# Seven block products instead of eight in a float32 feed-forward

**Profile.** One profiled execution on the slowest core, in us unless ns is written; L12 is line 12 of the kernel. 1 busy time (PEld: TensorE's weight loads), 2 busy tenths in 40 slices (PEclk: granted clock), 3 DMA queues, 4 the chain that ended last, 5 costly groups with the idle time before them and its releaser, 6 DMA issues.

```text
span 1984.3 us, 20889 instructions
## 1 busy us (share of the span) xinstructions
PE 1838.7 (93%) x7986; PEld 1363.2 (69%) x7986; DVE 1029.6 (52%) x2541; ACT 534.7 (27%) x1283; POOL 331.7 (17%) x347
## 2 busy tenths in 40 slices
PE   6999999999999999999999999999998787887777
PEld 5877788888887788888888878895444343443223
DVE  6995675410797322001201432347976777677755
ACT  3253221100224322110002554214222322222224
POOL 2000001000000000000000000013454444444442
PEclk9999999999999999999999999999999999999999
DMA  9714579844452254449653332739999999999997
GB/s 396 289 57 170 204 271 422 350 152 149 149 214 85 86 195 148 149 149 212 244 196 128 138 107 85 302 140 404 414 422 421 421 421 421 421 422 421 421 422 294
DMA packets 73300, 521.59 MB, mean 263 GB/s; under 512 B 8304, under 2 KB 8560, under 8 KB 12272
## 3 DMA queue, kind: packets, MB, share of 16 engines
q0 software_dynamic: 46688, 331.90, 41.8%
q1 hardware_dynamic: 26512, 188.36, 25.1%
HBM read 514.98 MB, written 5.24 MB: 262 GB/s over the span
## 4 chain that ended last, share of the span: by engine, by line
PE 70%; DMA 18%; DVE 7%; ACT 3%; issue 1%; POOL 0%; SPq 0%; DVEq 0%; ACTq 0%; POOLq 0%
PE pj L668 19%; DMA region<-in_peer_uv,small 16%; PE pj L930 10%; PE pj L945 8%; PE st L1232 7%; PE pj L880 5%; DVE region L2258 2%; PE pj L681 2%; PE pj L974 1%; PE st L1140 1%; PE pj L1200 1%; PE pj L740 1%; DMA ring<-in_ring_w 1%; DMA xT<-in_peer_uv,small 1%; PE pj L1129 1%
## 5 line engine op out<-in xcount | busy, mean ns | idle before, releaser
L1232 PE MATMUL st<-region 128*128 128x512 f32 x940 | 439.4, 616 | 101.6 <-ACT region L1629 101.6
L1232 PEld LDWEIGHTS st<-region 128*128 128x128 f32 x940 | 178.1, 196 | 342.6 <-issue 182.8
L668 PE MATMUL pj<-hT,ring 128*128 128x256 f32 x1760 | 385.0, 380 | 1.0 <-ACT region L1441 1.0
L668 PEld LDWEIGHTS pj<-hT,ring 128*128 128x128 f32 x1760 | 332.6, 190 | 47.1 <-ACT region L1441 1.8
L2258 DVE CUSTOM_DVE_ANT_0 region<-region 128x1024 f32<-128x1024 f32 x235 | 286.6, 1223 | 147.5 <-DMA region<-in_peer_uv,small 145.4
L563 POOL DMA_INDIRECT region<-in_peer_uv,small x233 | 262.5, 1126 | 366.2 <-PE st L1232 298.0
L930 PE MATMUL pj<-region,ring 128*128 128x256 f32 x1024 | 221.9, 379 | 0.9 <-DMA ring<-in_ring_w 0.9
L930 PEld LDWEIGHTS pj<-region,ring 128*128 128x128 f32 x1024 | 194.4, 190 | 28.5 <-DMA ring<-in_ring_w 1.3
L1816 DVE SCALAR_TENSOR_TENSOR region<-region,first 128x255 f32<-128x255 f32 (+19 forms) x528 | 202.6, 463 | 0.0
L1629 ACT ACTIVATE region<-ident,small 128x128 f32<-128x128 f32 x256 | 89.2, 394 | 417.7 <-DVE small L2268 417.7
L1767 DVE TENSOR_TENSOR tmp<-xT,hT 128x256 f32<-128x256 f32 x32 | 13.6, 425 | 359.4 <-ACT hT L1313 359.4
(11 more groups left out here) (417 smaller groups left out, 2053.8 us busy)
## 6 DMA issues: line engine op xcount, KB each, us to landing
ring<-in_ring_w SPq DMA_DIRECT2D x156, 1024.0 KB, 4.8
region<-in_ada_rest POOLq DMA_DIRECT2D x40, 1024.0 KB, 12.4
region<-in_ada_first SPq DMA_DIRECT2D x8, 1024.0 KB, 18.5
region<-in_wqkv SPq DMA_DIRECT2D x2, 3072.0 KB, 11.7
region<-in_wcmp POOLq DMA_DIRECT2D x2, 2048.0 KB, 9.6
bias_dram<-region POOLq DMA_DIRECT2D x1, 4096.0 KB, 45.9
region<-in_w_o POOLq DMA_DIRECT2D x4, 1024.0 KB, 7.0
region<-in_peer_uv,small POOLq DMA_INDIRECT x237, 16.8
```

Of the source, the lines that this page charges most:

```text
L668: i = nc.tensor.matmul(b[:, m, :], w[:, k, P * m:P * m + P], hT[:, k, :], start=(k == 0), stop=(k == CT - 1))
L1232: i = nc.tensor.matmul(acc[:, u % 2, 512 * hf:512 * hf + 512], diag[:, m % NDIAG, :], uv[m % NBUF][:, D + 512 * hf:D + 512 * hf + 512], st ...
```

**Starting point.**

| | before |
|---|---|
| median of three runs | 1984.75 us |
| profiled execution, its span | 1984.3 us |
| PE busy | 1838.7 us (93%), 7986 instructions |
| weight loads (PEld) busy | 1363.2 us (69%) |
| DVE busy | 1029.6 us (52%) |
| ACT busy | 534.7 us (27%) |
| DMA, mean | 263 GB/s |
| granted TensorE clock | 9 (90% or more of full speed) in all 40 slices |

**Task.**

```python
mod = (c_act @ w_ada[l] + b_ada[l])
sh_mix, sc_mix, gt_mix, sh_mlp, sc_mlp, gt_mlp = split(mod, 6)
...
h = rms_norm(x, g_pre_mlp[l]) * (1 + sc_mlp) + sh_mlp
f = jnp.square(jax.nn.relu(h @ w_ff1[l])) @ w_ff2[l]
x = x + gt_mlp * rms_norm(f, g_post_mlp[l])
```

**Change tried.** In 14 of the 16 slots of the first product and all 16 of the second, the 2x2 block product of weights and activations is done with seven products of blocks (512 x 128 by 512 x 128) instead of eight (the Winograd form of Strassen's scheme). VectorE makes the sums of weight blocks (`left_sums`, four per slot), of activation blocks (`right_sums`), and recombines the seven accumulators from PSUM. The dots of the modulation are spread over the mixers and feed-forwards of both layers; the load of `wcmp` and `wgn` comes after the last slot, and the small bias tables lie elsewhere. A slot of the second weight now holds 1024 rows by 256 columns.

```diff
+SUM_BUFS = 3
+HIDDEN_SLOTS = list(range(2, 16))
+OUT_PAIRS = 4
...
+            def seven_products(l, job, g, right, banks, first=True, last=True, early=False):
...
+                order = (1, 2, 4, 5, 6, 7, 3) if early else (1, 5, 6, 7, 2, 4, 3)
+                for p in order:
+                    if p == 4 and early:
+                        pe.wait_ge(sem("right_summed"), T_PER_LAYER * l + 1)
+                    if p == 5:
+                        pe.wait_ge(sem("left_summed"), len(SEVENS[l]) * l + n + 1)
+                    for k in range(4):
+                        i = nc.tensor.matmul(dst[p], left[p][:, k, :], right[p](k), start=(first and p in (1, 2) and k == 0), stop=(last and p in (3, 7) and k == 3))
+                    if p == 7 and last:
+                        i.then_inc(sem("bank_made"), 1)
+                i.then_inc(sem("slot_used"), 1)
...
-                wide("w_ff1", l, list(range(16)), 16 * l + 8)
...
-                    for k in range(16):
-                        kk = 16 * (j % 2) + k
-                        i = nc.tensor.matmul(b[:, 0, :], w[:, k, :], U[:, kk, :], start=(kk == 0), stop=(kk == 31))
...
+                wide("w_ff1", l, [0, 1], 16 * l + 8)
...
+                        seven_products(l, ("w_ff2", l, 4 * p + q), g, by_u, seven_banks(g), first=(q == 0), last=(q == 3))
+                pe.wait_ge(sem("seven_summed"), PER_LAYER * (l + 1) - 1)
...
+                if job is None:
+                    act.wait_ge(sem("seven_summed"), PER_LAYER * l + len(HIDDEN_SLOTS) + c // 2 + 1)
+                    if c > 1:
+                        act.wait_ge(sem("y_summed"), CT * n + c)
+                    nc.scalar.activation(y_sq if c else y_acc, y[:, c, :], ACT.Square).then_inc(sem("proj_drained"), 1)
...
+                    nc.scalar.activation(y[:, c, :], y[:, c, :], ACT.Copy, scale=mod_scale[:, l, which, c:c + 1]).then_inc(sem("y_kept"), 1)
+                    act.wait_ge(sem("y_kept"), CT * n + c + 1)
+                    nc.scalar.activation(yg_sq if c else yg_acc, y[:, c, :], ACT.Square).then_inc(sem("y_squared"), 1)
...
+            def right_sums(of, dst):
+
+                b11, b12, b21, b22 = of
+                made = count(nc.vector.tensor_tensor(dst[0], b12, b11, ALU.subtract))
+                nc.vector.tensor_tensor(dst[2], b22, b12, ALU.subtract)
...
+            def left_sums(l, n, g=None, dst=None):
...
+                    s1 = count(nc.vector.tensor_tensor(sums[:, 0], a21, a22, ALU.add))
+                    nc.vector.tensor_tensor(sums[:, 2], a11, a21, ALU.subtract)
...
+                    dve.wait_ge(sem("seven_kept"), PER_LAYER * l + g + 1)
+                    u2 = count(nc.vector.tensor_tensor(kept[:, 1, :], kept[:, 0, :], kept[:, 1, :], ALU.add))
...
+                    dve.wait_ge(sem("slot_used"), job_at[job] + 1)
+                    nc.vector.tensor_tensor(dst[:, 0, :], kept[:, 0, :], made[:, 0, :], ALU.add)
...
+                    nc.vector.tensor_tensor(sums[:, 3], a12, sums[:, 1], ALU.subtract).then_inc(sem("left_summed"), 1)
...
+                    nc.vector.tensor_tensor(dst[:, 3, :], half_sums[:, 1, :], kept[:, 2, :], ALU.add).then_inc(sem("seven_summed"), 1)
...
+                for g in range(last):
+                    j = HIDDEN_SLOTS[g]
+                    left_sums(l, g + 2, g, pair_of(U, 2 * j))
+                    if j % 2 and j > 2:
+                        hidden_sums(l, j - 3)
+                    if g < 4:
+                        ada_chunks(1)
...
-                    if l == 0:
-                        ada_chunks((2, 1, 1, 0)[h])
+                    ada_chunks((2, 1, 1, 0)[h])
...
-                if l == 0:
-                    ada_chunks(4)
-                    modulation(0, 40, 48, (3,))
-                    ada_chunks(ADA_TILES // 2)
-                    modulation(1, 0, 48, (0, 1, 2, 3))
...
-                sum_pair(2 * l + 1)
+                feed_forward(l)
```

More of the change, by code:

```diff
@@ L33 @@
 ADA_BUFS = 4
+SUM_BUFS = 3
+HIDDEN_SLOTS = list(range(2, 16))
+OUT_PAIRS = 4
+SEVENS = [[("w_ff1", l, j) for j in HIDDEN_SLOTS] + [("w_ff2", l, j) for j in range(4 * OUT_PAIRS)] for l in range(DEPTH)]
+PER_LAYER = len(HIDDEN_SLOTS) + OUT_PAIRS
+T_PER_LAYER = 1 + 8
+FF_BANK = 36
 W_IN_ORDER = [8, 12, 9, 13, 10, 14, 0, 1, 2, 3, 11, 15, 4, 5, 6, 7]
@@ L111, in job_columns @@
     if name == "w_ff2":
-        return a[name][l][2048 * (j % 2):2048 * (j % 2) + 2048, P * (j // 2):P * (j // 2) + P]
+        rows = a[name][l][D * (j % 4):D * (j % 4) + D, 256 * (j // 4):256 * (j // 4) + 256].reshape(4, 2, P, 256)
+        return np.concatenate([rows[:, 0].reshape(-1, 256), rows[:, 1].reshape(-1, 256)])
     if name in ("q0", "q1", "q2", "q3"):
@@ L221, in build_program @@
         wqkv = cut(6144).rearrange("p (m c e) -> p m c e", m=3, c=2 * H)
+        c_act = cut(1024)
+        cut(1024)
         ada_in = cut(2048 * ADA_BUFS).rearrange("p (b m d) -> p b m d", b=ADA_BUFS, d=D)
-        c_act = cut(1024)
         def piece(lo, n):
@@ L237, in build_program @@
         k2T = [piece(lo, 1024).rearrange("p (g t) -> p g t", t=T) for lo in (15360, 14336)]
-        onehot = piece(16384, 512)
-        bias_w = piece(16896, 512)
-        rel = piece(17408, NH)
         mem_square = piece(8192, 1024)
@@ L278, in build_program @@
         small = sb("small", [P, 3584])
+        h_sums = tmp[:, :, :].rearrange("p c t -> p (c t)").rearrange("p (n k t) -> p n k t", n=4, t=P)
+        u_sums = [piece(lo, 2048).rearrange("p (k t) -> p k t", t=P) for lo in (20480, 8192, 10240, 12288)]
+        w_sums = [piece(lo, 2048).rearrange("p (n k m) -> p n k m", n=4, m=P) for lo in (14336, 16384, 18432)]
+        kept_sevens = [small[:, lo:lo + 512].rearrange("p (n t) -> p n t", n=4) for lo in (0, 512)]
         def small_piece(lo, n, rows=P):
@@ L290, in build_program @@
         vwide = first[:, 1760:2016]
+        half_sums = vwide.rearrange("p (n t) -> p n t", n=2)
         to_row = first[:, 2016:2080].rearrange("p (r c) -> p r c", c=CT)
+        rel = small_piece(1088, NH)
+        onehot = small[0:64, 1104:1616]
+        bias_w = small[64:P, 1104:1616]
         wvg = small_piece(1024, 2 * H * 2 * H)
@@ L359, in build_program, with seven_banks @@
         ms = [ctx.enter_context(nc.psum_tensor(f"ms{i}", [P, 2, T], F32)) for i in range(2)]
+        st_half = [st[:, 4 * k:4 * k + 4, :].rearrange("p c t -> p (c t)").rearrange("p (b n t) -> p b n t", b=2, n=4) for k in range(2)]
+        pj_pair = [pj[k].rearrange("p a t -> p (a t)").rearrange("p (n t) -> p n t", n=4) for k in range(2)]
+        def seven_banks(g):
+            k = g % 3 if g < len(HIDDEN_SLOTS) else 2 if (g - len(HIDDEN_SLOTS)) % 2 == 0 else 0
+            if k == 1:
+                return pj_pair[0], pj_pair[1]
+            half = st_half[1 - k // 2]
+            return half[:, 0], half[:, 1]
         sems = {}
@@ L512, in _ @@
             pool.dma_start(rel[0:N_BUCKETS, :], a["rel_bias_2"]).then_inc(sem("bias_in"), 16)
-            pool.wait_ge(sem("mix_ready"), DEPTH * CT)
-            pool.dma_start(wgn[:, :, :], a["wgn"]).then_inc(sem("wgn_in"), 16)
-            pool.dma_start(wcmp[0], a["wcmp"][0]).then_inc(sem("wcmp_in"), 16)
             pool.wait_ge(sem("bias_rows"), 2)
@@ L523, in _ @@
                 pool.dma_start(bias[s], src).then_inc(sem("toeplitz_in"), 16)
+            pool.wait_ge(sem("slot_used"), job_at[("w_ff2", DEPTH - 1, 4 * OUT_PAIRS - 1)] + 1)
+            pool.wait_ge(sem("seven_summed"), PER_LAYER * DEPTH)
+            pool.dma_start(wgn[:, :, :], a["wgn"]).then_inc(sem("wgn_in"), 16)
+            pool.dma_start(wcmp[0], a["wcmp"][0]).then_inc(sem("wcmp_in"), 16)
             pool.wait_ge(sem("memT_ready"), 1)
@@ L649, in turn_memory @@
             def turn_memory():
-                pe.wait_ge(sem("mem_scaled"), 2)
+                pe.wait_ge(sem("mem_in"), 19)
                 for c in range(CT):
@@ L660, in _ @@
                 i = column_sums((tmp[:, c, :],), 2 * c)
-            i.then_inc(sem("x_summed"), 1)
+            i.then_inc(sem("x_squared"), 1)
             spread_x()
@@ L707, in wide_first @@
                         step(1, late)
+            def seven_products(l, job, g, right, banks, first=True, last=True, early=False):
+                n = SEVENS[l].index(job)
+                w = ring_slot(job).rearrange("p (k n) -> p k n", n=256)
+                sums = w_sums[n % SUM_BUFS]
+                a_bank, b_bank = banks
+                left = {1: w[:, 0:4, 0:P], 2: w[:, 4:8, 0:P], 4: w[:, 4:8, P:2 * P],
+                        5: sums[:, 0], 6: sums[:, 1], 7: sums[:, 2], 3: sums[:, 3]}
+                dst = {1: a_bank[:, 0, :], 6: a_bank[:, 1, :], 5: a_bank[:, 2, :], 7: a_bank[:, 3, :],
+                       2: b_bank[:, 0, :], 3: b_bank[:, 1, :], 4: b_bank[:, 2, :]}
+                order = (1, 2, 4, 5, 6, 7, 3) if early else (1, 5, 6, 7, 2, 4, 3)
[9 more added lines that the diff above has]
+                i.then_inc(sem("slot_used"), 1)
             for l in range(DEPTH):
```

(181 more changed lines are left out.)

**Estimate beforehand.** TensorE was taken to bound the feed-forward. Slots -31, ends +6, starts +3, late ring load +3 and moved dots +2 summed to -17 us, so 1968 us was predicted, range 1952 to 1984.

**After the run.** Change in run time: -0.95%.

| | before | after |
|---|---|---|
| median | 1984.54 us | 1966.57 us (1964.58 to 1969.6) |
| ratio, 95% interval | | 0.9905 (0.9891 to 0.992) |
| profiled execution, its span | 1984.3 us | 1965.0 us |

The account below looks back on a forecast made before the run.

Parts of the forecast that it names:

- The gain of the slots: Feed-forward weight slots: 56 instructions at 114 ns make a slot 6.4 us instead of 6.9, 31 us less over 60 slots.
- Half the columns do not cost half the time: TensorE matmuls in the feed-forward: 128 columns take 114 ns each, against 217 ns for 256 columns.
- VectorE pays and keeps up: VectorE's work per slot: about 4.6 to 5.2 us, below 6.4; 7.0 to 7.6 us with a pair of modulation dots.
- The longer ends: End of each second product: some nine serial operations of 0.4 us on two tiles, about 3 us per layer new.
- The late ring load in layer 1: Layer 1's feed-forward: a load taking 21.55 us to land comes some 3 us late behind three slots of 6.4 us.
- The start of each feed-forward: Start of each feed-forward: 1 to 2 us added to the path, 3 us in the sum.
- the dots moved into layer 1's heads: Modulation dots moved into layer 1's heads: may cost 2 us.
- The feared way to the other side: Seven-product slots: VectorE's work reaches about 7.5 us and TensorE follows, giving about 2035 us; slower was given 0.09.

**Why the prediction held, and which of its terms did not.**

The kernel took 1966.57 us where 1968 was forecast. The main cause stands: TensorE bounds the feed-forward, and a slot of seven products takes 6.25 us instead of 6.91, 60 x 0.65 = 39 us less. With an eighth product added, at the same pace of 111.7 ns an instruction, the kernel took 2015.08 us, slower than before. But 39 us became 18, and that this lies so near the forecast is luck: four terms of the sum were mis-sized, the gain by 8 us, the ends by 8, the late load by 2.5 and the starts with the moved dots by 5, and the errors cancelled to 2 us.

- *The gain of the slots, forecast as 31 us*, was 39. The price of a 128-column instruction, 114 ns, came from the third block; it was 111.7 ns. Over 56 x 60 instructions the 2.3 ns are 7.7 us. The row it came from already held the right price: its 128 instructions are two runs of 64, and the 7.31 us of each include the 0.275 us latency of its last one. Without it the pace is (7.31 - 0.275)/63 = 111.7 ns; busy time divided by count is the pace only where the run is long. The first of the two runs, in order of time in the kernel before:

```profile
1290.93 7.31 PE L1129 MATMUL pj<-region 128*128 128x128 f32 x64
```

- *Half the columns do not cost half the time*: held, by little. 256 columns took 110.51/512 = 216 ns and 128 columns 111.7, where half would be 108; over all slots the 3.7 ns are 12 us. Fewer columns would not have been cheaper: the 24 instructions of only 48 columns with full 128-column weights took 2.76 us, 115 ns each. The Trainium skill, "TensorE: Matmul & The Clock Gate", section "LDWEIGHTS (loading the stationary operand)", puts a load at its columns divided by 1.2 in ns, an estimate of 107 ns for 128 columns; these 115 ns lie 8% above it. Narrow weights alone do not make an instruction faster either: four of 256 columns with weights 4 columns wide took 1.03 us with a latency of 0.379 us, (1.03 - 0.379)/3 = 217 ns each. The 128 instructions of 128 columns with weights 30 columns wide did take only 7.14/128 = 56 ns each, but the kernel writes them in turn to two strips of 32 output partitions, and a pair takes 111.6 ns. Whether the weights or the columns hold a full 128-column instruction at 111.7 ns is not shown.
- *VectorE pays and keeps up*: held. It worked 1253 us instead of 1030, 3.7 us more for each of the 60 slots, and TensorE waited 0.6 us for a left sum, behind a late ring load.
- *The longer ends, forecast as 3 us a layer*, cost 7.4 and 7.0 us. The step that failed took the end for VectorE's and ScalarE's serial operations alone; these are 3.5 us in which TensorE does nothing. The granted clock in the 9.0 us behind that wait was 0.50, the 1.2 GHz level, and the 24 instructions of the column sums took 5.32 us instead of 2.76. With dummy matmuls in the wait the clock stayed at 1.00, the end took 12.2 us instead of 15.7 and 15.3, and the kernel 1962.08 us against some 1967.4; so about 3.9 us of each longer end were the serial operations and 3.3 the clock. The Trainium skill, "TensorE: Matmul & The Clock Gate", section "What's actually happening", says that the reduced clock is the default and that activity releases it; this trace agrees, by 0.50 behind the idle wait and 1.00 with the wait filled.
- *The late ring load in layer 1, forecast as 3 us*, cost 5.5. The stop of 3.4 and 0.6 us and the lower clock behind it took 6.8 us: with a 4 MB store moved off that stretch, 672 instructions took 75.25 us instead of 82.1. But the load queued behind the store came late in turn, and the kernel took 1968.59 us. Of the 6.8 us the kernel before had lost 1.4 already, as its load was not quite hidden: the second product took 112.84 us in layer 1, 0.96 of them for another matmul, against 110.51 in layer 0. The term had the mechanism and left out the clock. The chain of waits of the kernel before, layer 1's second product:

```profile
865.63 27.63 PE pj L930 x128
893.26 0.96 PE ms L922 x2
...
922.95 55.52 PE pj L930 x256
```

- *The start of each feed-forward (3 us) and the dots moved into layer 1's heads (2 us)* cost next to nothing: layer 1's mixer took 249.49 us instead of 249.33, and layer 0's -12.3 us are the slots' 19.6 less the end's 7.4.

The sum as it was: -39.2 + 14.3 + 5.5 + 0.2 = -19.2 us, against -19.3 between the two profiled executions. Where the gain went shows best by halves: with seven products in the first product alone the kernel took 1967.19 us, at the same ratio of 0.9905 as the whole change. The first product's 28 slots bring all of the 18 us; the second product's 32 slots bring 20.9 us and lose nearly all of it to the two longer ends (14.3 us) and the stop (5.5 us).

The feared way to the other side, VectorE as the new bound at 7.5 us a slot, did not come: its left sums took 0.69 us each (0.65 was forecast), with idle time before them.

**What to carry to other kernels.**

A scheme that trades matmuls for additions is to be priced by the pace of the narrower matmuls, not by their columns: here seven eighths of the work took 6.25/6.91 = 0.90 of the time. Read that pace without the latency of the last matmul of a short run. Then look at the end of the product: what recombines the last tiles stands on the path where nothing follows, and a wait of TensorE is paid twice, by itself and by the lower clock behind it; filling the wait with dummy matmuls got back 6.6 us of the two ends' 14.3. A faster consumer also uncovers a load that had just been hidden, and moving the traffic that delays it only helps if nothing later in the same queue is needed soon.

**What the hardware showed that was not expected.**

A wait of 3.5 us brought the granted clock from 0.99 to 0.50, and it was still there 9.0 us later although TensorE was busy for 8.94 of them, with small matmuls one after the other; the same sums ran at 1.00 where matmuls filled the wait. The pace of the 128-column instructions did not move between 56 and 64 to a slot: 111.7 ns in both.
